# Modulation columns in groups of 2048 over four loop bodies, split by partition quarter, turned on VectorE

### Which function is being tuned?

```python
for l in range(DEPTH):                                           # DEPTH = 2
    mx = split(silu(c) @ mod_w[l] + mod_b[l], N_MOD)             # mod_w[l]: 1024 x 9216
    mh = split(silu(c_ctx) @ mod_w[l] + mod_b[l], N_MOD)
    x = x + 0.5 * mx[2] * swiglu(modulate(rms_norm(x, norm_ffn1[l]), mx[0], mx[1]), ffn1_w_in[l], ffn1_w_out[l])
    h = h + 0.5 * mh[2] * swiglu(modulate(rms_norm(h, norm_ffn1[l]), mh[0], mh[1]), ffn1_w_in[l], ffn1_w_out[l])
    ux, uh = modulate(rms_norm(x, norm_mix[l]), mx[3], mx[4]), modulate(rms_norm(h, norm_mix[l]), mh[3], mh[4])
    yx, yh = token_mixer(ux, uh, ...)
    x = x + mx[5] * yx
    ...                                                          # second feed-forward with mx[6], mx[7], mx[8]
return rms_norm(x, final_norm)
```

### Which lines change?

The 32 background groups become eight wide groups of 2048 columns, each spread over four bodies. A body loads two 128-row chunks of the weight at all 2048 columns (the same 2 MB per body) and adds their share into one PSUM bank; the bank is complete after the fourth body. Each partition quarter now holds other columns of the group (every fourth run of 32), where before each quarter held a partial sum of the same columns. After the fourth body VectorE reads the bank with one 32x32-block transpose and copies the wanted columns to the store; TensorE's transposes and ScalarE's copies of the background groups are gone. Loops whose bodies carry modulation are written out body by body, and the distribution over the phases is 5, 4, 5, 2 / 4, 4 / 4, 4 in place of 5, 4, 5 / 4, 5 / 4, 5. The diff, cut to its core:

```diff
@@ -133,12 +133,36 @@
-    BG = {(0, 1): (0, N_START), (0, 2): (1, 0), (1, 1): (1, 9)}
-    BG_PARTS = {(0, 1): {("in", 0): 5, ("out", 0): 4, ("in", 1): 5}, (0, 2): {("in", 0): 4, ("in", 1): 5},
-                (1, 1): {("in", 0): 4, ("in", 1): 5}}
+    BG_PARTS = {(0, 1): {("in", 0): 5, ("out", 0): 4, ("in", 1): 5, ("out", 1): 2}, (0, 2): {("in", 0): 4, ("in", 1): 4},
+                (1, 1): {("in", 0): 4, ("in", 1): 4}}
     BG_COUNT = {k: sum(v.values()) for k, v in BG_PARTS.items()}
-    BG_BASE = {k: N_START + sum(BG_COUNT[o] for o in BG if o < k) for k in BG}
+    BG_BASE = {k: N_START + sum(BG_COUNT[o] for o in BG_COUNT if o < k) for k in BG_COUNT}
     START_GROUPS = (0, 2, 1, 3)
+    N_COLS = N_MOD * D
+    WIDE = 4 * MG
+
+    def wide_parts(s):
+
+        first = N_START * MG + s * WIDE
+        parts, at = [], 0
+        while at < WIDE:
+            l, col = divmod(first + at, N_COLS)
+            n = min(WIDE - at, N_COLS - col)
+            parts.append((at, l, col, n))
+            at += n
+        return parts
+
+    def wide_of(G):
+
+        return divmod(G - N_START, DC // 2)
+
+    def wide_loads(G):
+
+        return 16 * sum(len(wide_parts(wide_of(g)[0])) for g in range(N_START, G + 1))
+
+    def wide_done(l, col):
+
+        return N_START + -(-(l * N_COLS + col - N_START * MG) // WIDE)
     def jobs(l):
@@ -207,7 +231,7 @@
         h_lo = place(st, "h_lo", [P, FH, TOK], F32R)
         sg = place(st, "sg", [P, 2, TOK])
         hf = place(st, "hf", [P, 2, TOK])
-        mod_w = place(st, "mod_w", [P, 2, MK, MG])
+        mod_w = place(st, "mod_w", [P, 2, WIDE])
     with ExitStack() as st:
         tok_rows = place(st, "tok_rows", [P, 2 * TT, D])
         mod_first = place(st, "mod_first", [P, N_START, DC, MG])
@@ -277,6 +301,14 @@
         elif n - lo == 1:
             body(lo)
+    def bodies(eng, n, body, mods, peel=False):
+
+        if mods:
+            for i in range(n):
+                body(i)
+        else:
+            turns(eng, n, body, peel)
+
     def finished(ph, j, c, i=0, per=0):
         return ph.at(j, c, i, per)[1] + 1
@@ -307,11 +339,13 @@
         if (part, half) not in parts:
             return None
         names = list(parts)
-        return BG_BASE[l, f] + sum(parts[o] for o in names[:names.index((part, half))]), parts[part, half]
+        first = BG_BASE[l, f] + sum(parts[o] for o in names[:names.index((part, half))])
+        lead = 1 if part == "in" and half == 0 and norm_of(l, f) else 0
+        return {lead + q: first + q for q in range(parts[part, half])}
     def mods_done(l, f):
-        return N_START + sum(BG_COUNT[k] for k in BG if k <= (l, f))
+        return N_START + sum(BG_COUNT[k] for k in BG_COUNT if k <= (l, f)) // (DC // 2)
     MEAN_AT = {TOK: 2, SEQ: 4}
     SPREAD_AT = {TOK: 5, SEQ: None}
...
@@ -519,31 +553,33 @@
                     act.wait_ge(S("rstd_spread"), k + 1)
                     act.activation(rstd[:, 0:n], bank[:, 5, 0:n], ACT.Copy).then_inc(S("rstd_copied"), 1)
-        def load_mod(G, l, group):
-
-            wait(act, S("mod_mm"), 2 * G)
-            w = t["mod_w"][l].rearrange("(k p) c -> p k c", p=P)
-            for kh in range(2):
-                act.dma_start(mod_w[:, kh], w[:, MK * kh:MK * kh + MK, bass.ds(group * MG, MG)]).then_inc(mod_loaded[kh], 16)
+        def load_mod(G):
+
+            act.wait_ge(S("mod_mm"), 2 * G)
+            s, b = wide_of(G)
+            for par in range(2):
+                for at, l, col, n in wide_parts(s):
+                    w = t["mod_w"][l].rearrange("(k p) c -> p k c", p=P)
+                    act.dma_start(mod_w[:, par, at:at + n], w[:, 2 * b + par, col:col + n]).then_inc(mod_loaded[par], 16)
         def copy_mod(G):
             act.wait_ge(S("mod_mm"), 2 * G + 2)
             wait(act, S("mod_turned"), G)
             act.activation(mod_part[:], bank[:, 6, :], ACT.Copy).then_inc(S("mod_copied"), 1)
-
-        def mod_plan(l, f, G):
-            layer, first = BG[l, f]
-            return layer, first + G - BG_BASE[l, f]
         def ffn(l, f):
             k = norm_of(l, f)
             n = norm_tokens(k)
             nxt = norm_of(l, f) + 1
-            if (l, f) in BG and k:
-                G = BG_BASE[l, f]
+            if (l, f) in BG_BASE and k:
                 act.wait_ge(S("u_ready"), DC * k + 1)
-                load_mod(G, *mod_plan(l, f, G))
+                load_mod(BG_BASE[l, f])
+
+            def next_mod(mods, i):
+
+                if mods and i in mods and mods[i] + 1 < BG_BASE[l, f] + BG_COUNT[l, f]:
+                    load_mod(mods[i] + 1)
             for half in (0, 1):
                 key = (l, f, "in", half)
                 ph = phases[key]
...
@@ -574,20 +610,13 @@
                         elif not start:
                             for j in range(2):
                                 hi(ph, j, c + 1, i, 2)
-                        if c == 1 and mods and not (start and k):
-                            G = mods[0] + i - (1 if half == 0 and k else 0)
-                            copy_mod(G)
-                            if more:
-                                load_mod(G + 1, *mod_plan(l, f, G + 1))
+                        if c == 1:
+                            next_mod(mods, i)
                         if start and c == 0 and k:
                             first_silu()
                         else:
                             silu(c + i * 2, c, i)
-                if mods and mods[0] + mods[1] == BG_BASE[l, f] + BG_COUNT[l, f]:
-                    turns(act, FH // 2 - 1, body, peel=half == 0)
-                    body(FH // 2 - 1, more=False)
-                else:
-                    turns(act, FH // 2, body, peel=half == 0)
+                bodies(act, FH // 2, body, mods, peel=half == 0)
                 first_hi(following(key))
                 silu(FH - 1, FH - 1)
                 key = (l, f, "out", half)
...
@@ -893,9 +920,20 @@
             parts = bank[:, 7, :].rearrange("p (a j r) -> p r a j", a=MGC, j=4)[:, 0:2]
             dve.tensor_reduce(modcol[:, layer, :, bass.ds(group * MGC, MGC)], parts, AX_X, ALU.add).then_inc(S("mod_kept"), 1)
-        def mod_plan(l, f, G):
-            layer, first = BG[l, f]
-            return layer, first + G - BG_BASE[l, f]
+        def wide_extract(mods, i):
+
+            if not (mods and i in mods and wide_of(mods[i])[1] == DC // 2 - 1):
+                return
+            G = mods[i]
+            dve.wait_ge(S("mod_mm"), 2 * G + 2)
+            link(dve.transpose(mod_part[:], bank[:, 6, :]))
+            rows = mod_part[:].rearrange("p (a r) -> p r a", r=32)[:, 0:2]
+            parts = wide_parts(wide_of(G)[0])
+            for at, l, col, n in parts:
+                last = dve.tensor_copy(modcol[:, l, :, col // P:(col + n) // P], rows[:, :, at // P:(at + n) // P])
+                if at + n < WIDE:
+                    link(last)
+            last.then_inc(S("mod_kept"), 1)
         def update(done, b, m, k, n):
@@ -946,30 +984,26 @@
                 def body(i):
                     start = half == 0 and isinstance(i, int) and i == 0
-                    with_mods = mods and not (start and k)
-                    G = mods[0] + i - (1 if half == 0 and k else 0) if with_mods else None
                     if start and k:
                         first_hidden()
                     else:
                         hidden(0 + i * 2, 0)
                     hidden(1 + i * 2, 1)
-                    if with_mods:
-                        mod_extract(G, *mod_plan(l, f, G))
-                turns(dve, FH // 2, body, peel=half == 0)
+                    wide_extract(mods, i)
+                bodies(dve, FH // 2, body, mods, peel=half == 0)
                 hidden(FH - 1, FH - 1)
                 if half == 0:
-                    dve.wait_ge(S("mod_kept"), BG_BASE[l, f] + BG_PARTS[l, f].get(("in", 0), 0) if (l, f) in BG else mods_done(l, f))
+                    dve.wait_ge(S("mod_kept"), wide_done(l, (3 if f == 1 else 9) * D))
                     columns_gate(k)
                 else:
                     if k < 5:
-                        dve.wait_ge(S("mod_kept"), mods_done(l, f))
+                        dve.wait_ge(S("mod_kept"), wide_done(nxt // 3, (nxt % 3 * 3 + 2) * D))
                         columns_norm(nxt)
                     link(dve.memset(ssq[:], 0.0))
                 m0 = out_step(l, f, half)
                 mods = bodies_of_mods(l, f, "out", half)
                 def body(i):
-                    G = mods[0] + i if mods else None
                     for c in range(2):
                         update(finished(phases[l, f, "out", half], 1, c, i, 2), 4 + c, c + i * 2, k, n)
                         if half == 1:
...
@@ -1273,9 +1306,8 @@
             half_pair(0, 0, (lambda: None, second_round, third_round, lambda: mod_turn(3)))
             half_pair(1, 0)
             half_pair(0, DC // 2)
-            mod_rounds(BG_BASE[0, 1])
+            wide_rounds(BG_BASE[0, 1])
```

(50 more changed lines are left out.)

### What did one profiled run look like?

One profiled execution on the slowest core, in us unless ns is written; L12 is line 12 of the kernel. 1 busy time (PEld: TensorE's weight loads), 2 busy tenths in 40 slices (PEclk: granted clock), 3 DMA queues, 4 the chain that ended last, 5 costly groups with the idle time before them and its releaser, 6 DMA issues.

```text
span 2054.8 us, 30793 instructions
## 1 busy us (share of the span) xinstructions
PE 2003.8 (98%) x10670; PEld 1640.2 (80%) x10670; DVE 752.8 (37%) x1291; ACT 671.2 (33%) x1063; POOL 1011.6 (49%) x835
## 2 busy tenths in 40 slices
PE   6999999999999999999999999999999899999998
PEld 4777777887667888778877887787778777999998
DVE  4222122357761214523122353221223775464213
ACT  3322222243443223422222242222223444444433
POOL 2444444452213444445444444444445432987997
PEclk9999999999999999999999999999999999999999
DMA  9555654243112333553454236524533521655664
GB/s 327 171 170 173 199 174 154 77 110 108 42 42 72 102 92 95 167 168 117 119 164 157 72 108 199 175 86 144 173 114 91 146 77 52 182 166 151 181 180 133
DMA packets 436978, 278.92 MB, mean 136 GB/s; under 512 B 25218, under 2 KB 398460, under 8 KB 436652
## 3 DMA queue, kind: packets, MB, share of 16 engines
q1 hardware_dynamic: 401868, 206.79, 34.1%
q10 hardware_dynamic: 34944, 71.05, 9.9%
q0 software_dynamic: 96, 0.16, 0.0%
HBM read 276.92 MB, written 1.05 MB: 135 GB/s over the span
## 4 chain that ended last, share of the span: by engine, by line
PE 85%; POOL 5%; issue 5%; DVE 3%; DMA 1%; ACT 0%; POOLq 0%; ACTq 0%; SPq 0%; DVEq 0%
PE bank L1203 26%; PE bank L1204 25%; PE bank L1205 25%; POOL w_lo L429 5%; PE bank L1304 3%; DVE u_lo L877 1%; PE bank L1559 1%; PE bank L1312 1%; PE bank L1541 1%; PE bank L1494 1%; DVE tmp L864 1%; PE bank L1441 1%; DMA tok_rows<-in_ctx 1%; DMA dft_tok<-in_c_dft_tok 0%; PE bank L1377 0%
## 5 line engine op out<-in xcount | busy, mean ns | idle before, releaser
L429 POOL TENSOR_TENSOR w_lo<-w_raw,w_hi 128x512 fp32r<-128x512 f32 (+2 forms) x824 | 1009.0, 1253 | 1032.1 <-ACT w_hi L461 1031.7
L1203 PE MATMUL bank<-u_hi,w_hi 128*128 128x512 f32 (+1 forms) x2016 | 739.9, 367 | 11.9 <-DVE u_lo L877 7.7
L1204 PE MATMUL bank<-u_lo,w_hi 128*128 128x512 f32 (+1 forms) x2016 | 725.8, 360 | 0.0
L1205 PE MATMUL bank<-u_hi,w_lo 128*128 128x512 f32 (+1 forms) x2016 | 725.7, 360 | 0.0
L1203 PEld LDWEIGHTS bank<-u_hi,w_hi 128*128 128x128 f32 x2016 | 385.6, 191 | 95.7 <-issue 35.3
L461 ACT ACTIVATE w_hi<-w_raw 128x1024 fp32r<-128x1024 f32 (+2 forms) x412 | 385.8, 968 | 170.5 <-PE bank L1205 154.8
L1205 PEld LDWEIGHTS bank<-u_hi,w_lo 128*128 128x128 f32 x2016 | 385.1, 191 | 57.2
L1204 PEld LDWEIGHTS bank<-u_lo,w_hi 128*128 128x128 f32 x2016 | 385.8, 191 | 54.9 <-issue 1.7
L922 DVE TENSOR_TENSOR hf<-bank,sg 128x512 f32<-128x512 f32 (+1 forms) x85 | 53.1, 625 | 641.2 <-ACT sg L557 641.2
L557 ACT ACTIVATE sg<-bank 128x512 f32<-128x512 f32 (+1 forms) x85 | 46.3, 544 | 647.3 <-PE bank L1205 647.3
L1203 PE MATMUL bank<-h_hi,w_hi 128*128 128x512 f32 (+1 forms) x704 | 256.2, 364 | 0.0
(11 more groups left out here) (153 smaller groups left out, 1545.4 us busy)
## 6 DMA issues: line engine op xcount, KB each, us to landing
w_raw<-in_ffn_w_in SPq DMA_DIRECT2D x176, 512.0 KB, 3.9
mod_w<-in_mod_w ACTq DMA_DIRECT2D x64, 1024.0 KB, 7.1
w_raw<-in_w_in SPq DMA_DIRECT2D x68, 512.0 KB, 3.7
w_raw<-in_ffn_w_out SPq DMA_DIRECT2D x64, 384.0 KB, 3.4
w_raw<-in_ffn_w_out SPq DMA_DIRECT2D x64, 320.0 KB, 3.2
mod_first<-in_mod_w SPq DMA_DIRECT2D x4, 2048.0 KB, 12.4
w_raw<-in_w_o SPq DMA_DIRECT2D x16, 512.0 KB, 3.9
w_raw<-in_w_in SPq DMA_DIRECT2D x16, 256.0 KB, 3.5
```

The source lines that it names most:

```text
L429: pool.tensor_tensor(w_lo[:, slot, k0:k1, :], w_raw[:, slot, k0:k1, :], w_hi[:, slot, k0:k1, :].bitcast(F32), ALU.subtract).then_inc(S("w_ ...
L1203: pe.matmul(dst, w_hi[:, slot, kk, :], hi_[:, ka, 0:n], start=start, stop=False)
L1204: pe.matmul(dst, w_hi[:, slot, kk, :], lo_[:, ka, 0:n], start=False, stop=False)
L1205: return pe.matmul(dst, w_lo[:, slot, kk, :], hi_[:, ka, 0:n], start=False, stop=stop)
```

### How long did it take before?

| what | value |
|---|---|
| time, median of 3 executions | 2059.88 us (2055.66 to 2061.75) |
| profiled execution's own time | 2056.63 us |
| its span | 2054.8 us |
| TensorE busy | 2003.8 us (98%) |
| GpSimd busy | 1011.6 us (49%) |
| VectorE busy | 752.8 us (37%) |
| ScalarE busy | 671.2 us (33%) |
| chain that ended last, on TensorE | 85% of the span |
| granted TensorE clock, mean | 0.99 |

### Faster or slower?

Change in run time: -0.83%.

The changed kernel takes 2042.33 us (median of four executions, 2040.37 to 2044.14) against 2060.82 us of the kernel before (four executions, 2055.66 to 2062.01). The medians lie 18.5 us apart. The ratio, estimated over the executions and not as the quotient of the two medians, is 0.9917 with a 95% interval of 0.9905 to 0.9929: 0.83% faster, which at 2060.82 us is 17.1 us (14.6 to 19.6). The ratios further down are made in the same way, over fast executions alone; one slow execution of 3888.86 us, of the old kernel with its loops written out, is thereby left out of its ratio.

A forecast was written before the change was run, and what follows sets the result against it. TensorE, busy 98% of the span, was taken to bound the kernel. Removing 32 turns of 0.44 us saves 14 us, other terms nearly nothing, giving 2046 us, range 2036 to 2057 in 8 cases of 10; faster 0.70.

The forecast's parts named there:

- TensorE is the limit where the change acts: In the stages carrying modulation: TensorE's matmuls follow without a gap; VectorE and ScalarE work counts only if TensorE waits for it.
- longer code and saved loop turns: Unrolled bodies that carry modulation: more code to load against fewer loop turns, both put at nearly nothing.
- 0.44 us per turn: TensorE's stream at each background group: 0.90 us pass where 0.46 us would do; 32 x 0.44 = 14 us saved.
- that row: Profile row by tile shapes in the old kernel: 144 transposes busy 22.0 us, 0.61 us for four, partly overlapping their neighbours.
- No new wait: VectorE's transposes after the fourth body's hidden unit: TensorE expected not to wait for the bank.
- the unit of about 11 us: Another unit of TensorE's work after the fourth body's hidden unit, before TensorE needs the bank again: about 11 us.
- The 0.7 us wait ahead of the transposes: TensorE's wait in front of the old kernel's transposes, called small: 0.7 us.
- The rival: Modulation's matmuls, 32-column runs, stride 128: half rate would add 61.6 us against 14 saved, about 2107 us; slower 0.11.
- the rows of the loads: Weight loads of the modulation: the same bytes in longer runs.

### Why the prediction held, and where it was short

**The main cause: 32 turns left TensorE's stream.** The kernel went from 2060.82 to 2042.33 us (ratio 0.9917). With nothing but the four transposes of each of the 32 background groups, and the waits on them, left out of the old kernel, it took 2040.56 us (ratio 0.9909); with the same number of idle transposes put back into the new kernel, 2057.13 us (ratio 0.9990 to the old kernel). The one edit makes the gain and the other takes it back, so the rest of the change is carrier and not cause. The loop bodies say the same: an "in" body that carries modulation takes 24.36 us of TensorE's stream in the old kernel and 23.88 us in the new one, 23.88 us in the old kernel without the transposes, and 24.36 us in the old kernel with its loops written out.

**What bounds the kernel.** The prediction said that TensorE is the limit where the change acts (busy 98% of the span), and that only what leaves its stream counts. That held: TensorE's busy time fell by 16.7 us and the span by 16.2 us. ScalarE's copies, which were also taken away, are worth nothing by themselves: cut to one column in the old kernel, they left the time at ratio 0.9992 (0.9977 to 1.0007). The prediction put longer code and saved loop turns at nearly nothing; the written-out bodies, as long as the rolled ones, bear that out.

**The price of a turn was taken a little too low.** A turn is the four transposes of one group. The prediction had 0.44 us per turn, read from the last matmul ahead of it to the second one behind it, and 32 x 0.44 = 14 us. Measured over whole bodies, a turn costs 0.48 us (24.36 against 23.88 us), because the following matmuls also start some hundredths late: 32 x 0.48 = 15.4 us. The measured gain is 17.1 us by the ratio (14.6 to 19.6) and 18.5 us by the medians. So 15.4 us lies inside the interval and the predicted 14 us just below it; the predicted time, 2046 us, was 3.7 us too high, and its range (2036 to 2057) held the result. What makes up the difference between 15.4 us and the measured gain is not settled: the interval does not tell it from nothing, and it does not lie in the bodies. Between the profiled executions of the two kernels, 15.4 of the 16.2 us by which the span fell are in the bodies.

**How a duration misleads here.** The four transposes of a turn have records of 272 ns each (median), and the group of 36 turns in the old kernel is busy 22.0 us, 0.61 us for a turn. The prediction took that row as agreeing with its 0.44 us, but it is too long also for the 0.48 us that a turn costs. The Trainium skill, page "TensorE: Matmul & The Clock Gate", section "Part 4: PE-mode transpose", gives about 275 ns for a 128x128 transpose in one kernel's context. The trace agrees with that as the length of a record. In the stream, though, a transpose costs 0.48 / 4 = 0.12 us, since records overlap. Starts of neighbours give the price; the four record lengths, added up, give more than double.

**No new wait.** The prediction expected none for VectorE's transposes, as they come after the fourth body's last unit. In the trace the transpose (0.70 us) and its copy (0.54 us) are done 6.1 us before TensorE writes the bank again, 5.2 us in the tightest of the eight groups. That is less room than the unit of about 11 us which the prediction named, because VectorE comes to the transpose only some 4 us after TensorE has ended the body (139.22 against 135.39 us). The 0.7 us wait ahead of the transposes, which the prediction counted as a small part of the turns, belonged to the four starting groups and is still there.

**The rival did not come.** The strongest way to a slower kernel was that matmuls reading 32-column runs at a stride of 128 might run at half rate and cost 61.6 us. They take 61.6 us for 512 records, mean 598 ns, in both kernels, and a body with the strided ones takes the same 23.88 us as a body of the old kernel without its transposes: the strided stream costs nothing here. For the rows of the loads, now up to 8 KB instead of 2 KB, the median time to landing of a 1 MB load went from 7.1 to 7.0 us.

### What carries over to other kernels?

On an engine that never pauses, a small helper operation costs the delay of its neighbours' starts, times its count; measure that from the starts, over a whole loop body rather than up to the next neighbour. Where a result is spread over partition quarters as partial sums only to be turned and added, let each quarter hold other columns and let PSUM add up over time: a block-wise transpose on an idle engine then suffices, and the saturated engine is spared. Before crediting a change of many parts, take out the one suspected part in the old kernel and put it back alone in the new one.

### What did the runs show of the hardware that was not expected?

The granted clock of TensorE can differ between executions in one and the same stretch. The next two fences show windows of 16 us around the start of a feed-forward, first of the kernel after, then of the changed kernel with the turns put back (columns: us, busy us and instructions of each engine, granted clock, share of the DMA engines, GB/s). Near the middle of each window TensorE runs a row of 32 matmuls of only four columns, at 830.8 to 834.3 us in the first and from 841.7 us on in the second.

```profile
826.10:834.10 8.00, 8.00 (x51) 6.81 (x49) 5.58 (x14) 3.21 (x8) 3.39 (x3) 1.00 0.45 131
834.10:842.10 8.00, 8.00 (x38) 6.65 (x38) 8.00 (x17) 5.81 (x12) 4.87 (x4) 1.00 0.07 22
```

```profile
837.90:845.90 8.00, 8.00 (x48) 6.96 (x46) 6.47 (x17) 3.52 (x8) 2.50 (x3) 0.90 0.45 131
845.90:853.90 8.00, 8.00 (x26) 6.41 (x26) 8.00 (x15) 6.39 (x12) 5.64 (x4) 0.67 0.22 60
```

TensorE is called busy for the whole of both, yet in the second kernel the clock falls to its lower level, 1.2 GHz, for part of the stretch (mean 0.67 in its second half), and 26 matmuls start where 38 did. The fall comes inside the row of four-column matmuls, where the step from start to start goes from 0.11 to 0.21 us:

```profile
844.12 0.25 PE L1274 MATMUL bank<-shift_split,w_hi 128*128 128x4 f32 x1
844.23 0.25 PE L1275 MATMUL bank<-shift_split,w_lo 128*128 128x4 f32 x1
844.34 0.34 PE L1274 MATMUL bank<-shift_split,w_hi 128*128 128x4 f32 x1
844.54 0.35 PE L1275 MATMUL bank<-shift_split,w_lo 128*128 128x4 f32 x1
```

The profile shows no gap of the engine in that window before the fall. The kernel after ran the same row at 1.00. The turns put back are not what makes the fall: the profiled execution of the old kernel with its loops written out has it in the same row (mean 0.67 in the 8 us from 839.0 us on), and the profiled execution of the old kernel itself, with its turns, does not (1.00). The profiled execution with the turns put back took 2064.60 us at a mean clock of 0.984, against a median of 2057.13 us, so single profiles of this kernel should not be compared to within a few microseconds without the clock beside them. What decides between the two levels was not tried.
